# Leaving out the indexer for query tiles 0 and 1

### Which function is being tuned?

```python
def dsa_attention(q, k, v, qi, ki, wi, topk):      # S = 2048, topk = min(256, S // 4) = 256
    def block(bi):                                 # Q_BLOCK = 128 queries
        ...
        dots = jnp.einsum('bqhd,bsd->bqhs', qib, ki).astype(jnp.float32)
        score = jnp.einsum('bqhs,bqh->bqs', jax.nn.relu(dots), wib) * idx_scale
        score = jnp.where(causal[None], score, -jnp.inf)
        _, sel = lax.top_k(score, topk)
        valid = sel <= qpos[None, :, None]
        ...                                        # softmax attention over the selected keys

for l in range(DEPTH):                             # DEPTH = 1
    x = x + 0.5 * swiglu(rms_norm(x, ffn1_norm[l]), ...)
    z = rms_norm(x, mix_norm[l]) @ w_in[l]
    q, k, v, qi, ki, wi, u, g_attn, g_pool = jnp.split(z, SPLIT_POINTS, axis=-1)
    ...
    y_attn = dsa_attention(q, k, v, qi, ki, wi, topk)
    x = x + (jax.nn.sigmoid(g_attn) * (y_attn @ proj_attn[l])
             + jax.nn.sigmoid(g_pool) * (y_pool @ proj_pool[l])) @ w_out[l]
    x = x + 0.5 * swiglu(rms_norm(x, ffn2_norm[l]), ...)
```

### Which lines change?

Tiles 0 and 1 lose the steps `i0`, `i1`, `i2`, `sc` and `br`. Their mask step no longer reads scores: it compares the causal mask with -1 for the diagonal block, and for tile 1 sets the first 128 columns to 1. It waits for the table step `tab` 20 in the plan, and for the causal mask in the kernel. All semaphore counts of the index queries shift by two. `make_plan` runs again without these steps, so the order of every engine is written anew.

```diff
+FIRST = 2
...
 def make_plan():
...
-            for tl in range(4):
-                t = 4 * c + tl
-                need = [("lm", LOAD_AT[2, c]), ("kt", c)] + ([("i2", t - 1)] if tl else [])
+            for t in range(max(4 * c, FIRST), 4 * c + 4):
+                need = [("lm", LOAD_AT[2, c]), ("kt", c)] + ([("i2", t - 1)] if t % 4 and t > FIRST else [])
...
     def scores():
         no = 0
-        for t in range(NT):
+        for t in range(FIRST, NT):
...
-            yield [("tile", t)], ("br", t, 0), [("dve", span * 0.00105 + 0.5 if t >= 2 else 0.2)], None
+            if t >= 2:
+                yield [("tile", t)], ("br", t, 0), [("dve", span * 0.00105 + 0.5)], None
...
-            need = [("cn", t, NIT - 1) if t >= 2 else ("br", t, 0)] + turned
+            need = [("cn", t, NIT - 1) if t >= 2 else ("tab", 20)] + turned
             yield need, ("mk", t), [("dve", span * 0.0006 + 0.5)], None
...
+        def indexed(t):
+            return t + 1 - FIRST
...
-                        e.tensor_reduce(out=lo, in_=sc[t % 2][:, 0:span - 128], ...)   # for t >= 2
-                        e.memset(lo, -1.0e29).then_inc(v_c, 1)                          # for t < 2
+                        e.tensor_reduce(out=lo, in_=sc[t % 2][:, 0:span - 128], ...)
...
-                    e.wait_ge(v_c, marks["lo"])
                     if t:
                         e.wait_ge(p_mx, MASKS_TO[t - 1])
-                    e.tensor_scalar(out=maskb[:, 0:span], in0=sc[t % 2][:, 0:span], scalar1=lo, ...)
+                    if t >= 2:
+                        e.wait_ge(v_c, marks["lo"])
+                        e.tensor_scalar(out=maskb[:, 0:span], in0=sc[t % 2][:, 0:span], scalar1=lo, ...)
+                    else:
+                        if t == 0:
+                            e.wait_ge(g_set, 4)
+                        else:
+                            e.memset(maskb[:, 0:128], 1.0)
+                        e.tensor_scalar(out=maskb[:, span - 128:span], in0=cmask, scalar1=-1.0, scalar2=None, op0=ALU.is_ge).then_inc(v_mk, 1)
```

More of the change, by code:

```diff
@@ L171, in mix_in @@
                 yield [("i1", t, 0)], ("i1", t, 1), [("dve", 1.0)], None
-                yield [("i1", t, 1)] + ([("tile", t - Q_RING)] if t >= Q_RING else []), ("i2", t), [("pe", 0.35), ("act", 0.6)], ((1, RING), 1)
+                yield [("i1", t, 1)] + ([("tile", t - Q_RING)] if t >= Q_RING + FIRST else []), ("i2", t), [("pe", 0.35), ("act", 0.6)], ((1, RING), 1)
             yield from next_mix(1, c, ("i0", 4 * c + 3))
@@ L210, in scores @@
                 if j == 0 and s0 == 0:
-                    need += [("i2", t), ("kt", c)] + ([("mk", t - 2)] if t >= 2 else [])
+                    need += [("i2", t), ("kt", c)] + ([("mk", t - 2)] if t >= FIRST + 2 else [])
                 us = n / 512
@@ L326, in make_plan @@
     for t in range(NT):
-        tile_end.append((tile_end[-1] if t else -1) + len(score_units(t)))
+        tile_end.append((tile_end[-1] if t else -1) + (len(score_units(t)) if t >= FIRST else 0))
     count = 0
@@ L336, in finish @@
         if what[0] == "sc" and what[1] in tile_end:
-            done["tile", tile_end.index(what[1])] = when
+            done["tile", max(t for t in range(NT) if tile_end[t] == what[1])] = when
         if what[0] == "fin" and len(what) == 2:
@@ L649, in build_nc @@
         p_ga, p_pa, p_gp, p_pp, p_wo = sem("p_gate_attn"), sem("p_proj_attn"), sem("p_gate_pool"), sem("p_proj_pool"), sem("p_mix_out")
-        UNITS = [(t, j, s0, n) for t in range(NT) for (j, s0, n) in score_units(t)]
+        UNITS = [(t, j, s0, n) for t in range(FIRST, NT) for (j, s0, n) in score_units(t)]
         UNIT_OF = {u[:3]: i for i, u in enumerate(UNITS)}
-        LAST_UNIT = [max(i for i, u in enumerate(UNITS) if u[0] == t) for t in range(NT)]
+        LAST_UNIT = {t: max(i for i, u in enumerate(UNITS) if u[0] == t) for t in range(FIRST, NT)}
         KEYS = [(t, jj) for t in range(NT) for jj in range(t + 1)]
@@ L786, in tensor @@
                         jc = j + c // 4
-                        if t % 4 == 0 and c % 4 == 0:
+                        if (t % 4 == 0 or kind == "i0" and t == FIRST) and c % 4 == 0:
                             e.wait_ge(d_mw[jc % MW_SLOTS], 16 * (jc // MW_SLOTS + 1))
@@ L790, in tensor @@
                     mm.then_inc(p_zi if kind == "i0" else p_zq, 1)
-                    busy[b] = (a_zi if kind == "i0" else a_zq, t + 1)
+                    busy[b] = (a_zi, indexed(t)) if kind == "i0" else (a_zq, t + 1)
                 elif kind == "i2":
                     t, b = step[1:]
-                    e.wait_ge(v_qir, t + 1)
+                    e.wait_ge(v_qir, indexed(t))
                     take(b)
@@ L798, in tensor @@
                     tr.then_inc(p_qiT, 1)
-                    busy[b] = (a_qiT, t + 1)
+                    busy[b] = (a_qiT, indexed(t))
                 elif kind == "q3":
@@ L830, in tensor @@
                     if j == 0 and s0 == 0:
-                        e.wait_ge(a_qiT, t + 1)
+                        e.wait_ge(a_qiT, indexed(t))
                         e.wait_ge(a_kT, 2 * (t // 4) + 2)
@@ L965, in scalar @@
                             e.wait_ge(p_qT, 4 * c)
-                            e.wait_ge(p_qiT, 4 * c)
+                            e.wait_ge(p_qiT, 4 * c - FIRST)
                         if c >= 2:
@@ L986, in scalar @@
                     t, b = step[1:]
-                    e.wait_ge(p_zi, t + 1)
-                    if t % 4 == 0:
+                    e.wait_ge(p_zi, indexed(t))
+                    if t % 4 == 0 or t == FIRST:
                         e.wait_ge(p_kt, t // 4 + 1)
@@ L991, in scalar @@
                     else:
-                        e.wait_ge(p_qiT, t)
+                        e.wait_ge(p_qiT, indexed(t - 1))
                     e.activation(out=zi, in_=bank(b), func=AF.Copy).then_inc(a_zi, 1)
@@ L995, in scalar @@
                     t, b = step[1:]
-                    e.wait_ge(p_qiT, t + 1)
-                    if t >= Q_RING:
+                    e.wait_ge(p_qiT, indexed(t))
+                    if t >= Q_RING + FIRST:
                         e.wait_ge(p_s, LAST_UNIT[t - Q_RING] + 1)
@@ L1020, in scalar @@
                         e.wait_ge(p_qT, 4)
-                        e.wait_ge(p_qiT, 4)
+                        e.wait_ge(p_qiT, indexed(3))
                     elif u % 4 == 0:
@@ L1076, in scalar @@
                         if m % 8 == 0:
-                            e.wait_ge(v_qir, m // 2 + 8)
+                            e.wait_ge(v_qir, indexed(m // 2 + 7))
                         if m >= 1:
@@ L1083, in scalar @@
                     elif m == 28:
-                        e.wait_ge(v_qir, 16)
+                        e.wait_ge(v_qir, indexed(15))
                         e.wait_ge(g_qa, 16)
@@ L1263, in vector @@
                     if step[2] == 0:
[L1264 to L1267, removed]
+                        e.wait_ge(a_zi, indexed(t))
+                        if t > FIRST:
+                            e.wait_ge(v_qir, indexed(t - 1))
+                        if t % 4 == 0 or t == FIRST:
                             e.wait_ge(v_kk, t // 4 + 1)
@@ L1320, in vector @@
                     if h == 0:
-                        if t >= 2:
+                        if t >= FIRST + 2:
                             e.wait_ge(v_mk, t - 1)
@@ L1335, in vector @@
                         e.wait_ge(v_c, c)
[L1336 to L1339, removed]
-                            e.memset(lo, -1.0e29).then_inc(v_c, 1)
-                            c += 1
+                        e.tensor_reduce(out=lo, in_=sc[t % 2][:, 0:span - 128], axis=AX.X, op=ALU.min).then_inc(v_c, 1)
+                        c += 1
                         marks["lo"] = c
@@ L1375, in vector @@
                         marks["lo"] = c
-                    e.wait_ge(v_c, marks["lo"])
                     if t:
                         e.wait_ge(p_mx, MASKS_TO[t - 1])
-                    e.tensor_scalar(out=maskb[:, 0:span], in0=sc[t % 2][:, 0:span], scalar1=lo, scalar2=None, op0=ALU.is_ge).then_inc(v_mk, 1)
+                    if t >= 2:
+                        e.wait_ge(v_c, marks["lo"])
+                        e.tensor_scalar(out=maskb[:, 0:span], in0=sc[t % 2][:, 0:span], scalar1=lo, scalar2=None, op0=ALU.is_ge).then_inc(v_mk, 1)
+                    else:
[4 more added lines that the diff above has]
+                        e.tensor_scalar(out=maskb[:, span - 128:span], in0=cmask, scalar1=-1.0, scalar2=None, op0=ALU.is_ge).then_inc(v_mk, 1)
                 elif kind == "qk":
@@ L1463, in gpsimd @@
                         elif o < 3:
-                            e.wait_ge(p_zi, 4 * co + 4)
+                            e.wait_ge(p_zi, indexed(4 * co + 3))
                         elif o < 5:
@@ L1558, in gpsimd @@
                             e.wait_ge(p_qT, m // 2 + 8)
-                            e.wait_ge(p_qiT, m // 2 + 8)
```

(1 more changed line is left out.)

### What did one profiled run look like?

The page is one execution under the profiler, slowest core; times in us unless marked ns, Lnnn a source line. Parts: engine busy times, 40 slices in busy tenths (PEclk is TensorE's granted clock), DMA queues, the critical chain, the costliest instruction groups (busy, mean ns, idle before and its releaser), DMA issues.

```text
span 1689.2 us, 26057 instructions; the slowest of 8 cores (1680.6 to 1689.2 us)
## 1 busy us (share of the span) xinstructions
PE 1508.2 (89%) x7128; PEld 643.9 (38%) x7128; DVE 1059.0 (63%) x1668; ACT 957.1 (57%) x1759; POOL 543.8 (32%) x689
## 2 busy tenths in 40 slices
PE   4988888898999989889998999889887899996998
PEld 2433433343434434333343344333323343333343
DVE  3412487758767776887687857988858656642211
ACT  1121356654766876566768875668785957741110
POOL 1133344434523434634234122452203411115110
PEclk9999999999999999999999999999997999998899
DMA  6999957796879777479984786477773596565797
GB/s 119 152 176 174 183 97 116 125 192 115 128 130 154 137 131 153 79 120 174 174 142 82 132 152 124 81 125 116 129 149 83 94 140 112 100 133 115 108 154 150
DMA packets 63067, 221.70 MB, mean 131 GB/s; under 512 B 7120, under 2 KB 7376, under 8 KB 62928
## 3 DMA queue, kind: packets, MB, share of 16 engines
q0 software_dynamic: 53424, 186.34, 69.0%
q1 hardware_dynamic: 9504, 33.70, 6.1%
HBM read 389.55 MB, written 16.78 MB: 241 GB/s over the span
## 4 chain that ended last, share of the span: by engine, by line
PE 42%; ACT 18%; DVE 17%; issue 12%; DMA 8%; POOL 2%; ACTq 1%; DVEq 1%; SPq 0%; POOLq 0%
PE pp L708 9%; PE pp L720 9%; PE pp L736 8%; ACT maskb L1046 8%; PE pp L881 4%; DVE sc L1326 3%; DVE maskb L1360 3%; DMA fw<-ffn_up 3%; ACT R L1037 2%; DMA fw<-ffn_down 2%; PE pp L868 2%; PE pp L903 2%; PE pp L789 2%; ACT sm L1048 2%; DMA xs<-x 2%
## 5 line engine op out<-in xcount | busy, mean ns | idle before, releaser
L708 PE MATMUL pp<-hT,fw 128*128 128x512 bf16 x1408 | 350.2, 385 | 33.8 <-DMA fw<-ffn_up 12.8
L720 PE MATMUL pp<-hT,fw 128*128 128x512 bf16 x1408 | 348.6, 385 | 0.0
L736 PE MATMUL pp<-gT,fw 128*128 128x512 bf16 x1408 | 330.8, 385 | 17.3 <-DMA fw<-ffn_down 11.8
L1451 POOL DMA_DIRECT2D fw<-ffn_up x176 | 98.5, 560 | 477.0 <-PE pp L720 386.7
L1037 ACT ACTIVATE R<-pp,wabs 128x512 f32<-128x512 f32 (+3 forms) x320 | 187.5, 623 | 90.2 <-DVE sc L1326 56.6
L1326 DVE SCALAR_TENSOR_TENSOR sc<-R,wsgn,sc 128x512 f32<-128x512 f32 (+3 forms) x280 | 220.1, 802 | 22.9 <-ACT R L1037 10.0
L1046 ACT ACTIVATE maskb<-sc,sm 128x384 bf16<-128x384 f32 (+13 forms) x154 | 201.4, 1308 | 54.3 <-DVE sm L1366 50.3
L708 PEld LDWEIGHTS pp<-hT,fw 128*128 128x128 bf16 x1408 | 130.9, 98 | 204.7 <-issue 65.8
L736 PEld LDWEIGHTS pp<-gT,fw 128*128 128x128 bf16 x1408 | 133.6, 99 | 189.2 <-issue 45.1
L720 PEld LDWEIGHTS pp<-hT,fw 128*128 128x128 bf16 x1408 | 133.7, 99 | 165.8 <-issue 22.6
L956 ACT ACTIVATE th<-pp 128x512 f32<-128x512 f32 x118 | 70.2, 595 | 171.3 <-PE pp L708 171.0
(11 more groups left out here) (184 smaller groups left out, 2056.3 us busy)
## 6 DMA issues: line engine op xcount, KB each, us to landing
fw<-ffn_up POOLq DMA_DIRECT2D x176, 512.0 KB, 6.7
fw<-ffn_down POOLq DMA_DIRECT2D x88, 512.0 KB, 6.8
mw<-mix_w POOLq DMA_DIRECT2D x46, 512.0 KB, 7.9
mw<-mix_w POOLq DMA_DIRECT2D x56, 384.0 KB, 6.6
xs<-x SPq DMA_DIRECT2D x32, 512.0 KB, 10.3
x<-xs SPq DMA_DIRECT2D x16, 512.0 KB, 8.3
out<-xs SPq DMA_DIRECT2D x16, 512.0 KB, 6.5
mw<-mix_w POOLq DMA_DIRECT2D x4, 400.0 KB, 6.3
```

What stands on the lines that cost most here:

```text
L708: mm = e.matmul(bank(b), lhsT=wv[:, c, :], rhs=hT[:, c, :], start=c == 0, stop=c == 7)
L720: mm = e.matmul(bank(b), lhsT=wv[:, c, :], rhs=hT[:, c, :], start=c == 0, stop=c == 7)
L736: mm = e.matmul(bank(b), lhsT=fslot[i % FW_SLOTS][:, q % 16 * 128:q % 16 * 128 + 128], rhs=gT[:, f, :], start=f == 0, stop=f == 21)
L1451: e.dma_start(out=fslot[i % FW_SLOTS], in_=up_d[k][:, 2048 * j:2048 * j + 2048]).then_inc(d_fw[i % FW_SLOTS], 16)
```

### What were the times without the change?

| | before |
|---|---|
| time, median of 3 (range) | 1689.43 us (1689.0 to 1689.71) |
| span of the profiled execution, slowest core | 1689.2 us |
| spans of the eight cores | 1680.6 to 1689.2 us |
| TensorE matmul busy | 1508.2 us (89%) |
| VectorE, ScalarE, GpSimd busy | 1059.0, 957.1, 543.8 us |
| mean granted TensorE clock of the slowest core | 0.971 |

### What did the forecast say?

The prediction took TensorE to bound the kernel, busy 1508.2 of 1689.2 us. It took 7.5 us of removed TensorE work and 1 us of waits from 1689.4, giving 1681 us, range 1672 to 1690.

### Faster or slower?

Run time went up by 0.9%.

| | before | after |
|---|---|---|
| time, median of 6 | 1691.72 us | 1705.78 us |
| ratio to before, 95% interval | | 1.009 [1.007, 1.011] |
| span of the profiled execution | 1689.2 us | 1703.2 us |
| spans of the eight cores | 1680.6 to 1689.2 us | 1694.2 to 1703.2 us |
| mean granted clock of the cores | 0.969 to 0.974 | 0.963 to 0.968 |

A forecast was written before the change was run, and what follows sets the result against it.

The forecast's parts named there:

- TensorE bounds the kernel, and 7 to 8.7 us of its work go: At 200 to 330 us TensorE loses sixteen projection matmuls (4.3 us), eight transposes (0.8) and sixteen score matmuls (at most 3.6).
- Most of it arrives at the end, and with 1 us from waits the sum is 1681 us: Feed-forward work closes the gap left by the removed TensorE work; fewer score-matmul waits for ScalarE add 1 us.
- In one stretch, from 240 to 250 us, VectorE is busier than TensorE: From 240 to 250 us VectorE is busy 9.58 us and TensorE only 7.74, at a clock of 0.83.
- The plan's rewriting lets some microseconds of waits come or go: All engines' orders are rewritten from fixed guessed durations, so some microseconds of waits can come or go anywhere up to the end.
- VectorE's and ScalarE's savings lie beside the path: VectorE loses some 15 us and ScalarE some 8, paying only through TensorE's waits and an earlier search of tile 2.
- The other side: TensorE idles some 12 us more, at 1693 us, at the searches of the last tiles: Last tiles' searches fit worse against weight loads and feed-forward blocks; TensorE idles 12 us more, lower clock, 1693 us; slower 0.12.

### Why was the prediction wrong?

The main cause of the measured 15 us is the order of the engines' steps, which the kernel's planner writes anew for the smaller set of steps. The same change with the steps kept in the old order took 1684.6 us, 0.9959 of before with an interval of 0.9941 to 0.9976; in its new order it took 1705.78 us, 1.009 of before. So the removal brings about 7 us and the new order takes about 21.

- *TensorE bounds the kernel, and 7 to 8.7 us of its work go.* The direction was right, but the size was high. Sixteen projection matmuls at the 0.216 us that each takes in an unbroken run are 3.5 us, not 4.3. The score matmuls of two heads run side by side (they start within 0.01 us of each other), so they count once, 0.7 us at the full clock for all. With 0.4 us for eight transposes the work that went is 4.6 us.
- *Most of it arrives at the end, and with 1 us from waits the sum is 1681 us.* As the value of the removal alone this came near, at 1684.6 us with the order held fixed, but partly by luck. The 7 us gained (4 to 10 by the interval) stand against 4.6 us of work, and the wait of score matmuls for ScalarE, from which the 1 us was to come, was 25.7 us there and 24.0 before. Whether another 2 to 3 us come from elsewhere or are noise was not traced.
- *In one stretch, from 240 to 250 us, VectorE is busier than TensorE.* This reading was too narrow: from 260 to 270 us VectorE is busy 9.37 us and TensorE 7.94 at a clock of 0.83, and two further stretches of 10 us before 310 are like that (7.93 against 7.01, and 9.58 against 9.35). The sum did not use it.
- *The plan's rewriting lets some microseconds of waits come or go.* This is the step that failed. It was entered with no cost in the middle and a range of nine microseconds either way, without any row to size it. The new order cost 21 us. With all the work kept and one constant of the planner moved from 0.30 to 0.32, the kernel took 1739.96 us, 1.0276 of before: the order by itself can move the time by 48 us, more than five times the 8.5 us that the removal was forecast to bring.
- *VectorE's and ScalarE's savings lie beside the path.* ScalarE lost 8.3 us in the old order, as forecast (957.1 to 948.8), and 15.4 in the new, which also loads four tables fewer. VectorE was to lose some 15 us; it lost 12.1 in the old order and 2.9 in the new, because the same instructions ran longer there. Its busy time was not a fixed sum of prices, and its delays reached TensorE: the wait of score matmuls for ScalarE rose from 24.0 to 36.7 us where a slight fall was forecast.
- *The other side: TensorE idles some 12 us more, at 1693 us, at the searches of the last tiles.* The direction was named, and the lower clock with it (0.9654 instead of 0.9706); the size was short and the place mostly wrong. With the new order up to the masks and attention of tiles 0 to 3 and the old one after them, the time was still 1685.83 us; with the new order up to just before the attention of tile 8 it was 1697.6 us. Some 11 to 12 us are lost in the middle, in tiles 4 to 7 and the indexing of chunk 2, and 8 to 11 after it.

What in the new order costs is shown in part. VectorE operations that meet GpSimd's rotation of q take up to 2.96 us instead of 0.3 to 0.5; ScalarE waits for them and TensorE for ScalarE. With GpSimd's gain and rotation of q cut to one head of eight in both orders, the gap between them fell from 20.7 to 7.2 us. The other 7 us, and how much of the fall comes from q being ready sooner, were not taken apart. Nor was the cause of the 48 us of the changed constant: there VectorE's busy time grew by 4.4 us only.

The Trainium skill, page "SBUF — State Buffer", section "Who interferes with whom", states that a `tensor_scalar` in a two-port mode contends with GpSimd for a shared pair of ports, the loser being blocked and not slowed, and that a VectorE operation with two inputs in SBUF contends with a GpSimd instruction that reads SBUF. The trace agrees as far as the holding up goes, and does not show the mode: the product of 0.47 us took 2.73 beside GpSimd's rotation, and a product with one input in PSUM, started at 710.60 us, kept its 0.67 us beside a GpSimd operation at 710.72.

### What carries over to other kernels?

Where a program writes the order of all engines from fixed prices, a change of the work is two changes, and the second can be the larger: first run the new work in the old order, and judge the new order by itself. An order that was picked among several, as the one before was, sets a mark that the first order written for a new set of steps may miss; whether another constant of the planner finds a good order for the smaller set was not run. When forecasting such a change, size the order's share by a run that alters the order alone, or widen the range to several times the work's worth; and look for collisions between VectorE and GpSimd in the forms whose mean is far above their shortest instance.

### What did the runs show of the hardware?

A VectorE operation can be held up over several back-to-back GpSimd instructions: 2.73 us beside three of them, against 0.47 us alone, and 2.96 us for a product of only 128 columns, whose shortest like takes 0.27. Both ended 0.1 to 0.3 us after the third GpSimd instruction, although the product of 128 columns had started 0.25 us before the first. In all, with the steps in the old order, seven eighths less of GpSimd's gain and rotation of q (GpSimd busy 540.9 to 478.6 us) took 41 us from VectorE's busy time with the same 1639 instructions (1046.9 to 1006.0) and some 35 us from the kernel, although neither engine was busy for more than 62% of the span.
